# Attention with the weights applied to P before its transposition, V stationary in 64 columns, and the branches summed in PSUM channel-major

## The chip, the cores and the metric

The kernel runs on one core of one Trainium2 chip, as one launch. The metric is the device time of the launch in microseconds (us); lower is better. Inputs and outputs are float32.

## What is computed

The reference is a chain of a pooling and mLSTM block, an attention block with a compressed, a selected and a window branch ("NSA", 16 query heads, 4 key and value heads), a feed-forward block, an attention block with a window of 128 and sinks ("SWA", 16 query heads, 2 key and value heads), another feed-forward block and a norm, on 512 positions with 1024 channels. The change touches only the two attention blocks:

```python
    kc = compress(kc, cmp_pe[0], cmp_w1[0], cmp_w2[0])
    vc = compress(vc, cmp_pe[1], cmp_w1[1], cmp_w2[1])
    p_cmp = masked_softmax(s_cmp, cmask)
    o_cmp = jnp.einsum('bgrqc,bgcd->bgrqd', p_cmp.astype(vc.dtype), vc)
...
    o_win = banded_attention(q, kw, vw, WIN_LEN)
    o = gates[..., 0, None] * o_cmp + gates[..., 1, None] * o_slc + gates[..., 2, None] * o_win
    return from_q_groups(o) @ w_o
```

With 512 positions every block of keys is among the selected ones, so both the selected and the window branch are causal attention over all earlier keys, with different K and V. In SWA the denominator is `sum(exp(s - m)) + exp(sink - m)`, and there is one branch.

## The kernel before

The kernel is a hand-written program: each engine has its own instruction list, the engines wait on counting semaphores, and each engine works strictly in the order of its list. The projections run channel-major (channels on partitions, positions along the row) as triples of matmuls over a high and a low part of weights and activations (`XH`, `XL`, `WH`, `WL`); `linear("nsa_o")` and `linear("swa_o")` are the output projections behind the two attentions.

The attention works in **units**, `(c, pairs, m, i)`: `c` is a pair of heads, `pairs` how many such pairs a unit takes (2 for query blocks i = 0 and 1, 1 for i = 2 and 3; always 2 in SWA), `m` the branch (0 selected, 1 window; SWA only 0), `i` the block of 128 queries. NSA has 48 units (8, 8, 16 and 16 for i = 0 to 3), SWA 16 (4 for each i). A unit has i + 1 key tiles of 128 in NSA, and 1 (i = 0) or 2 in SWA. Unit v goes through these steps, each a function of one engine's list:

- TensorE `score(v)`: Q times K into two PSUM banks, one for each head `hh` of a pair (64 rows of the array each), and a mask added by a small matmul.
- VectorE `maxima(v)`: one reduction over both banks; in SWA two small operations more for the sink.
- ScalarE `exps(v)`: 2·pairs ACTIVATEs from PSUM into `PE_` in SBUF (query on partitions).
- TensorE `turn(v)`: the transpositions of P, 128x128 each, into two PSUM banks; then VectorE and ScalarE `evac(v)` copy one bank each to `PT_`.
- TensorE `output(v)`: P stationary (128 columns), V moving, 96 columns of which 64 are V and one is a column of ones, whose product is the sum of P.
- VectorE `output(v)`: reads that sum, forms gate over sum, and adds weight times product to the token-major accumulator `OA` (NSA), or scales (SWA).

The compressed branch is put into `OA` before that (`c_turn`, `c_out`). Behind the last unit, `attention_out` transposes `OA` on TensorE (32 transpositions), and ScalarE and VectorE make `XH` and `XL` from it. The lists run a unit's steps in a skewed order. TensorE: score(v+2), turn(v+1), output(v). ScalarE: exps(v+1), evac(v). VectorE: maxima(v+2), evac(v+1), output(v).

Of the kernel before, what the change touches and what calls it, by code (L numbers as in the profile page):

```python
# [57 lines left out]
for _name, _n in STAGES:  # L58
# [6 lines left out]
XST = [("in", 8), ("wo_pool", 8), ("wo_m", 8), ("nsa", 8), ("nsa_o", 8), ("gu0", 8), ("down0", FT),  # L65
       ("swa", 8), ("swa_o", 8), ("gu1", 8), ("down1", FT)]
# [15 lines left out]
NROW = 64  # L82

# [34 lines left out]
def build(nc, a):  # L118
    with ExitStack() as ctx:
# [29 lines left out]
        def carve(at, *shape):  # L149
# [48 lines left out]
        VS, VW = carve(o + 10240, NT, NG, 65), carve(o + 11280, NT, NG, 65)  # L198

        VN = 96  # L200
        v_rows = [arena[:, o + 10240 + 1040 * m:o + 10240 + 1040 * (m + 1) + VN - 65] for m in range(2)]
        v_pad = arena[:, o + 12320:o + 12352]
        o1 = o + 12352
        CW1 = [carve(o1 + 4096 * i, 16, 2 * P) for i in range(2)]
        OA = carve(o1, NT, 8, 2, DH)
# [13 lines left out]
        PTC = [carve(o1 + 10240 + 512 * i, 4, P) for i in range(2)]  # L219
# [12 lines left out]
        nmx, nmr, rec = four(122), four(138), four(4)  # L232
# [49 lines left out]
        cs_mm, cs_arg, cs_exp, cs_norm, cs_t, cs_tout, cs_o, cs_out = (  # L282
            sem(x) for x in ("cs_mm", "cs_arg", "cs_exp", "cs_norm", "cs_t", "cs_tout", "cs_o", "cs_out"))
        s_mm, nmax, p_exp, pt_mm, pt_d, pt_a, o_mm, o_done = (
            sem(x) for x in ("s_mm", "nmax", "p_exp", "pt_mm", "pt_d", "pt_a", "o_mm", "o_done"))
        oa_mm = sem("oa_mm")
# [6 lines left out]
        def psum(bank, n=S):  # L293
            return PS[:, bank, 0:n]
# [43 lines left out]
        def _(act):  # L338
# [192 lines left out]
            def c_tout(i):  # L531
                act.wait_ge(cs_t, i + 1)
                if i >= 2:
                    act.wait_ge(cs_o, 2 * (i - 1))
                nc.scalar.copy(PTC[i % 2], psum(6).rearrange("p (g t) -> p g t", g=NG)).then_inc(cs_tout, 1)

            def c_out(i):
                for gp in range(2):
                    act.wait_ge(cs_o, 2 * i + gp + 1)
                    nc.scalar.copy(OA[:, i, 4 * gp:4 * gp + 4].rearrange("p c a d -> p (c a d)"), psum(4 + gp)  # L540
                                   ).then_inc(cs_out, 1)
# [15 lines left out]
            c_out(0)  # L557
# [4 lines left out]
            c_out(1)  # L562
# [3 lines left out]
            c_out(2)  # L566
            c_tout(3)
            c_out(3)

            def attention(units, v0, swa):  # L570

                def exps(v):
# [22 lines left out]

                last = v0 + len(units)
# [5 lines left out]

            def attention_out(stage, n0):

                act.wait_ge(tile_used, W0[stage])
                for c in range(KT):
                    act.wait_ge(oa_mm, n0 + c + 1)
                    nc.scalar.copy(XH[:, c], psum(2 + c % 6)).then_inc(xh_ready, 1)
# [36 lines left out]
            attention_out("nsa_o", 0)  # L645
# [22 lines left out]
            attention_out("swa_o", KT)  # L668
# [19 lines left out]
        def _(dve):  # L688
# [258 lines left out]
            def behind_wo_m(k):  # L947
# [168 lines left out]
            def attention(units, v0, swa):  # L1116
# [26 lines left out]
                def output(v):  # L1143
                    c, pairs, m, i = units[v - v0]
                    dve.wait_ge(o_mm, v + 1)
                    o_ = PS[:, v % 2, 0:2 * pairs * VN].rearrange("p (h r x) -> p h r x", h=2, x=VN)
                    inv, total, w = (rec[:, n, :, 0:pairs] for n in range(3))
                    dst = OA[:, i, c:c + pairs].rearrange("p r h d -> p h r d")
# [618 lines left out]
```

## Time and profile before

| quantity | value |
|---|---|
| median of 3 runs | 1830.36 us (1829.05 to 1831.05) |
| profiled execution, its own time | 1830.13 us |
| its span | 1828.3 us |
| TensorE matmul busy | 1692.8 us (93%) |
| VectorE busy | 1047.2 us (57%) |
| ScalarE busy | 585.4 us (32%) |
| mean granted TensorE clock | 0.974 |

The span is the time from the first to the last instruction; the execution's own time has 1.8 us more around it. Busy is the time in which an engine has an instruction in work, not the share of its peak. The clock is the share of 2.4 GHz that was granted.

### The profile page before, as it was taken

Reading aid. Unit: us, or ns where it says so; the run is one execution under the profiler, and the core shown is the slowest. Engines: PE = TensorE matmul, PEld = TensorE weight load, DVE = VectorE, ACT = ScalarE, POOL = GpSimd, SP = SyncE. Lnnn points to the kernel's source line nnn. Section 1 sums busy time; section 2 is a strip of 40 time slices with the busy share of each in tenths; the row PEclk is TensorE's granted clock in tenths of the full one; section 3 lists DMA queues with packets and bytes.
Section 4 is the critical chain, followed back from the end, with each engine's and each line's share of the span. In section 5 each row is a group of like instructions: output and inputs, shape, how many; then the busy total and the mean of one; then the engine's idle time right before and its main releaser. Section 6 shows DMA issues by size and latency. Waiting matters only on the chain.

```text
span 1828.3 us, 20608 instructions
## 1 busy us (share of the span) xinstructions
PE 1692.8 (93%) x8180; PEld 1339.7 (73%) x8180; DVE 1047.2 (57%) x1503; ACT 585.4 (32%) x926; POOL 575.0 (31%) x244
## 2 busy tenths in 40 slices
PE   5899998979988889999999999998899999999996
PEld 4678646557767767778788887886678788887885
DVE  6991224475896467762655555447864555556444
ACT  4212333344311344443322222224343322222223
POOL 2344301125432200003344443443301444444443
PEclk9999999999988999999999999999899999999998
DMA  6222201104221100001223222222201222232231
GB/s 228 72 92 92 81 1 35 35 23 179 81 75 52 47 13 1 1 1 69 81 92 104 93 96 88 93 95 90 82 1 35 81 100 97 92 104 92 81 103 47
DMA packets 37567, 133.75 MB, mean 73 GB/s; under 512 B 4560, under 2 KB 4960, under 8 KB 36960
## 3 DMA queue, kind: packets, MB, share of 16 engines
q1 hardware_dynamic: 34992, 123.22, 19.3%
q10 hardware_dynamic: 2480, 9.22, 1.4%
q8 instruction: 65, 1.06, 0.2%
q14 instruction: 30, 0.25, 0.0%
HBM read 130.33 MB, written 2.10 MB: 72 GB/s over the span
## 4 chain that ended last, share of the span: by engine, by line
PE 78%; DVE 15%; ACT 3%; issue 2%; POOL 1%; ACTq 0%; DMA 0%; DVEq 0%; POOLq 0%
PE ps L1313 15%; PE ps L1315 15%; PE ps L1314 15%; PE ps L1572 5%; PE ps L1612 4%; PE ps L1614 4%; PE ps L1613 4%; PE ps L1540 3%; PE ps L1555 3%; PE ps L1340 2%; DVE sb_arena L776 2%; DVE sb_arena L796 1%; DVE sb_arena L1004 1%; PE ps L1544 1%; PE ps L1414 1%
## 5 line engine op out<-in xcount | busy, mean ns | idle before, releaser
L323 POOL TENSOR_TENSOR sb_w_lo<-sb_raw,sb_w_hi 128x1024 fp32r<-128x1024 f32 x227 | 556.8, 2453 | 1215.8 <-ACT sb_w_hi L357 1215.8
L1313 PE MATMUL ps<-sb_x_hi,sb_w_hi 128*128 128x512 f32 x1464 | 583.9, 399 | 63.4 <-DVE sb_arena L983 17.2
L1314 PE MATMUL ps<-sb_x_lo,sb_w_hi 128*128 128x512 f32 x1464 | 576.3, 394 | 0.0
L1315 PE MATMUL ps<-sb_x_hi,sb_w_lo 128*128 128x512 f32 x1464 | 576.0, 393 | 0.0
L357 ACT CAST sb_w_hi<-sb_raw 128x1024 fp32r<-128x1024 f32 x227 | 238.7, 1052 | 724.1 <-PE ps L1315 540.7
L1313 PEld LDWEIGHTS ps<-sb_x_hi,sb_w_hi 128*128 128x128 f32 x1464 | 278.9, 190 | 136.8 <-issue 20.5
L1315 PEld LDWEIGHTS ps<-sb_x_hi,sb_w_lo 128*128 128x128 f32 x1464 | 278.9, 191 | 59.6
L1314 PEld LDWEIGHTS ps<-sb_x_lo,sb_w_hi 128*128 128x128 f32 x1464 | 279.3, 191 | 57.9 <-issue 1.5
L1200 DVE TENSOR_TENSOR sb_x_lo<-sb_arena,sb_x_hi 128x512 fp32r<-128x512 f32 x44 | 97.6, 2229 | 117.3 <-ACT sb_x_hi L633 117.3
L1612 PE MATMUL ps<-sb_x_hi,sb_w_hi 128*128 128x512 f32 x352 | 139.1, 395 | 8.7 <-DVE sb_x_lo L1200 8.7
L1613 PE MATMUL ps<-sb_x_lo,sb_w_hi 128*128 128x512 f32 x352 | 138.7, 394 | 0.0
L1614 PE MATMUL ps<-sb_x_hi,sb_w_lo 128*128 128x512 f32 x352 | 138.4, 393 | 0.0
L1208 DVE TENSOR_TENSOR sb_arena<-ps,sb_rstd 128x512 f32<-128x512 f32 x44 | 30.4, 692 | 165.7 <-PE ps L1315 165.3
L1212 DVE SCALAR_TENSOR_TENSOR sb_arena<-sb_arena,sb_cols 128x512 f32<-128x512 f32 x44 | 119.9, 2725 | 1.6
L583 ACT ACTIVATE sb_arena<-ps,sb_small 128x256 f32<-128x256 f32 (+3 forms) x192 | 81.8, 498 | 87.0 <-DVE sb_small L1126 86.9
L1572 PE MATMUL ps<-sb_arena 128*128 128x96 f32 x864 | 105.3, 274 | 0.0
L1572 PEld LDWEIGHTS ps<-sb_arena 128*128 128x128 f32 x864 | 101.8, 193 | 0.0
L1612 PEld LDWEIGHTS ps<-sb_x_hi,sb_w_hi 128*128 128x128 f32 x352 | 67.1, 191 | 23.3 <-issue 9.5
L628 ACT ACTIVATE sb_arena<-sb_arena 128x512 f32<-128x512 f32 x44 | 27.8, 633 | 171.8 <-DVE sb_arena L1214 171.8
L1540 PE MATMUL ps<-sb_arena 64*128 64x256 f32 (+3 forms) x384 | 74.5, 466 | 3.9 <-issue 3.9
L1614 PEld LDWEIGHTS ps<-sb_x_hi,sb_w_lo 128*128 128x128 f32 x352 | 67.2, 191 | 14.3
L1613 PEld LDWEIGHTS ps<-sb_x_lo,sb_w_hi 128*128 128x128 f32 x352 | 67.2, 191 | 14.1
(234 smaller groups left out, 1608.3 us busy)
## 6 DMA issues: line engine op xcount, KB each, us to landing
sb_raw<-in_w SPq DMA_DIRECT2D x227, 512.0 KB, 3.2
sb_resid<-in_x SPq DMA_DIRECT2D x8, 256.0 KB, 6.0
sb_arena<-in_cmp_w1k ACTq DMA_DIRECT2D x1, 2048.0 KB, 9.5
sb_arena<-in_cmp_w1v ACTq DMA_DIRECT2D x1, 2048.0 KB, 15.3
out<-sb_resid SPq DMA_DIRECT2D x8, 256.0 KB, 2.1
sb_arena<-in_pool_w ACTq DMA_DIRECT2D x1, 1024.0 KB, 5.2
sb_arena<-in_invc ACTq DMA_DIRECT2D x1, 1024.0 KB, 7.2
sb_arena<-in_wg ACTq DMA_DIRECT2D x1, 768.0 KB, 8.4
```

The lines of the kernel that those rows point to most:

```text
L323: nc.gpsimd.tensor_tensor(WL[:, w % SPL], raw[:, w % RAW], WH[:, w % SPL].bitcast(F32), ALU.subtract).then_inc(tile_split, 1)
L357: nc.scalar.copy(WH[:, w % SPL], raw[:, w % RAW]).then_inc(hi_made, 1)
L1200: nc.vector.tensor_tensor(XL[:, f % 4], MID[:, f], XH[:, f % 4].bitcast(F32), ALU.subtract).then_inc(xl_ready, 1)
L1212: step.mark(nc.vector.scalar_tensor_tensor(CV[:, b], AP_[:, b, 1:1 + S], w[1], CV[:, b], ALU.mult, ALU.add))
L1313: mm(out, WH[:, s, k], XH[:, k], start=(k == 0), stop=False)
L1314: mm(out, WH[:, s, k], XL[:, k], start=False, stop=False)
L1315: ins = mm(out, WL[:, s, k], XH[:, k], start=False, stop=(k == KT - 1))
L1540: mm(s_[hh], QN[half, c + r, P * i:P * (i + 1)], K[half, k0:k0 + n], start=True, stop=False)
L1572: ins = mm(PS[:, v % 2, to:to + VN], PT_[:, v % 2, hh, p0:p0 + P], v_rows[0 if swa else m][:, at:at + VN], start=(n == 0), stop=(n == len( ...
L1612: mm(psum(k), WH[:, s, k], XH[:, x], start=(f == 0), stop=False)
L1613: mm(psum(k), WH[:, s, k], XL[:, x], start=False, stop=False)
L1614: ins = mm(psum(k), WL[:, s, k], XH[:, x], start=False, stop=(f == FT - 1))
```

## The change

The weight of a branch (gate over sum, or one over sum in SWA) is now multiplied into P while P is still query-major in SBUF. The sum comes from the exponential's accumulator output (`accum_out`). Then P is transposed, V (64 columns) is stationary and P moves, so that the product is channel-major; the two heads of a pair go to PSUM partitions 0 to 63 and 64 to 127. The compressed branch, the selected and the window branch add up in one PSUM region, from which ScalarE writes `XH` (`hidden_high`) and VectorE `XL` (`rest`). `OA`, `c_out`, `attention_out` and the column of ones are gone. The NSA region is emptied once for two units, the SWA region once for each.

```diff
# ScalarE
                             ins = nc.scalar.activation(PE_[:, v % 2, hh, n * r:n * (r + 1)],
                                                        PS[:, 2 + 2 * (v % 2) + hh, n * r:n * (r + 1)], ACT.Exp,
-                                                       bias=nmr[:, v % 4, hh, r:r + 1])
+                                                       bias=nmr[:, v % 4, hh, r:r + 1],
+                                                       accum_out=sums[:, v % 4, hh, r:r + 1])
                     ins.then_inc(p_exp, 1)
...
+                def hidden_high(u):
+                    c, pairs, m, i = units[per * u]
+                    act.wait_ge(o_mm, v0 + per * (u + 1))
+                    if u == 0:
+                        act.wait_ge(tile_used, W0["swa_o" if swa else "nsa_o"])
+                    nc.scalar.copy(XH[:, c:c + pairs, P * i:P * (i + 1)], PS[:, u % 2, 0:P * pairs].rearrange("p (r q) -> p r q", q=P)
+                                   ).then_inc(oh_ready, 1)
+
+                per, u0 = (1, len(NSA_UNITS) // 2) if swa else (2, 0)
                 last = v0 + len(units)
                 exps(v0)
                 for v in range(v0, last):
                     if v + 1 < last:
                         exps(v + 1)
                     evac(v)
+                    if v > v0 and (v - v0) % per == 0:
+                        hidden_high((v - v0) // per - 1)
+                hidden_high(len(units) // per - 1)
...
# VectorE
-                def output(v):
...
+                def weight(v):
                     c, pairs, m, i = units[v - v0]
+                    dve.wait_ge(p_exp, v + 1)
+                    total, out = sums[:, v % 4, :, 0:pairs], wn[:, v % 4, :, 0:pairs]
+                    inv = tot[:, :, 0:pairs]
                     if swa:
...
+                        nc.vector.reciprocal(out, inv).then_inc(w_ready, 1)
                     else:
...
+                        nc.vector.tensor_tensor(out, inv, g, ALU.mult).then_inc(w_ready, 1)
+                    dve.wait_ge(w_ready, v + 1)
+
+                def scale(v):
+                    c, pairs, m, i = units[v - v0]
+                    n = P * len(key_tiles(i, swa))
+                    for hh in range(2):
+                        for r in range(pairs):
+                            p = PE_[:, v % 2, hh, n * r:n * (r + 1)]
+                            ins = nc.vector.tensor_scalar(p, p, wn[:, v % 4, hh, r:r + 1], None, ALU.mult)
+                    ins.then_inc(p_scaled, 1)
+
+                def rest(u):
+                    c, pairs, m, i = units[per * u]
+                    at = slice(P * i, P * (i + 1))
+                    dve.wait_ge(oh_ready, u0 + u + 1)
+                    nc.vector.tensor_tensor(XL[:, c:c + pairs, at], PS[:, u % 2, 0:P * pairs].rearrange("p (r q) -> p r q", q=P),
+                                            XH[:, c:c + pairs, at].bitcast(F32), ALU.subtract).then_inc(merged, 1)
 
                 last = v0 + len(units)
                 maxima(v0)
                 maxima(v0 + 1)
+                weight(v0)
+                scale(v0)
                 evac(v0)
                 for v in range(v0, last):
+                    if v + 1 < last:
+                        weight(v + 1)
+                        scale(v + 1)
                     if v + 2 < last:
                         maxima(v + 2)
                     if v + 1 < last:
                         evac(v + 1)
-                    output(v)
...
+                    if (v + 1 - v0) % per == 0:
+                        rest((v - v0) // per)
...
# TensorE
                 def turn(v):
                     c, pairs, m, i = units[v - v0]
-                    pe.wait_ge(p_exp, v + 1)
+                    pe.wait_ge(p_scaled, v + 1)
...
+                    if not swa and m == 0:
+                        for r in range(pairs):
+                            mm(PS[:, u % 2, P * r:P * (r + 1)], BDV[:, c // 4, 2 * ((c + r) % 2):2 * ((c + r) % 2) + 2].rearrange(
+                               "p r d -> p (r d)"), PTC[i][:, (c + r) // 2], start=(r == 0), stop=False)
                     js = key_tiles(i, swa)
...
+                    V = (VS, VW)[m]
+                    for n, j in enumerate(js):
+                        for hh in range(2):
+                            g = hh if swa else 2 * (c // 4) + hh
+                            pt = PT_[:, v % 2, hh, 0:P * pairs * len(js)].rearrange("p (r j q) -> p j r q", r=pairs, q=P)
+                            ins = mm(PS[DH * hh:DH * hh + DH, u % 2, 0:P * pairs].rearrange("p (r q) -> p r q", q=P), V[:, j, g],
+                                     pt[:, n], start=(n == 0 and swa), stop=(n == len(js) - 1 and (swa or m == 1)))
                     ins.then_inc(o_mm, 1)
```

VectorE's list of the kernel before, in NSA at query block 3, two units in a row (L1126 is `maxima`, L1141 `evac`, L1160 to L1166 `output`):

```order
L1126 TENSOR_REDUCE sb_small<-ps 128x2 [waits s_mm,o_done]
L1141 COPY sb_arena<-ps 128x512 [waits o_mm,pt_mm]
L1160 RECIPROCAL sb_small<-ps 128x2 [waits o_mm]
L1162 TENSOR_TENSOR sb_small<-sb_small,sb_arena 128x2 [waits dve_step]
L1166 SCALAR_TENSOR_TENSOR sb_arena<-ps,sb_small,sb_arena 128x64 [waits dve_step]
L1166 SCALAR_TENSOR_TENSOR sb_arena<-ps,sb_small,sb_arena 128x64
```

Here the last three steps wait for TensorE alone. VectorE's list of the changed kernel at the same place, at the last two units of NSA (L1129 is `evac`, L1163 `rest`, L1143 and L1145 `weight`, L1154 `scale`):

```order
L1129 COPY sb_arena<-ps 128x512 [waits o_mm,pt_mm]
L1163 TENSOR_TENSOR sb_x_lo<-ps,sb_x_hi 128x128 [waits oh_ready]
L1143 RECIPROCAL sb_small<-sb_small 128x2 [waits p_exp]
L1145 TENSOR_TENSOR sb_small<-sb_small,sb_arena 128x2 [waits dve_step]
L1154 TENSOR_SCALAR sb_arena<-sb_arena,sb_small 128x512 [waits w_ready]
L1154 TENSOR_SCALAR sb_arena<-sb_arena,sb_small 128x512
```

Two waits of VectorE for ScalarE are new: `p_exp` ahead of the weight, and `oh_ready` ahead of the rest. ScalarE's list of the changed kernel at query block 3 (L570 is `exps`, L582 `evac`, L589 `hidden_high`):

```order
L582 COPY sb_arena<-ps 128x512 [waits o_mm,pt_mm]
L589 CAST sb_x_hi<-ps 128x128 [waits o_mm]
L570 ACTIVATE sb_arena,sb_small<-ps,sb_small 128x512 [waits pt_mm,nmax]
L570 ACTIVATE sb_arena,sb_small<-ps,sb_small 128x512
L582 COPY sb_arena<-ps 128x512 [waits o_mm,pt_mm]
```

The cast for a region of two units stands behind the exponentials and the copy of the following unit.

## Rows read from the trace of the kernel before

**Rows 1.** The page's part on the chain that ended last, by engine
```profile
PE 78%; DVE 15%; ACT 3%; issue 2%; POOL 1%; ACTq 0%; DMA 0%; DVEq 0%; POOLq 0%
```

**Rows 2.** Timeline, one unit of NSA at query block 3: start, us, engine, line
```profile
788.55 1.23 DVE L1126 TENSOR_REDUCE sb_small<-ps 128x2 f32<-128x1024 f32 x1 [0.47 <-PE ps L1544]
789.17 1.92 PE L1572 MATMUL ps<-sb_arena 128*128 128x96 f32 x16
789.81 1.26 ACT L583 ACTIVATE sb_arena<-ps,sb_small 128x512 f32<-128x512 f32 x2 [2.18 <-DVE sb_small L1126]
790.97 0.58 ACT L594 COPY sb_arena<-ps 128x512 f32<-128x512 f32 x1
791.02 1.13 PE L1540 MATMUL ps<-sb_arena 64*128 64x512 f32 x4
791.13 0.17 DVE L1160 RECIPROCAL sb_small<-ps 128x2 f32<-128x2 f32 x1 [0.75 <-PE ps L1572]
791.53 0.48 DVE L1166 SCALAR_TENSOR_TENSOR sb_arena<-ps,sb_small,sb_arena 128x64 f32<-128x64 f32 x2
792.20 1.04 PE L1555 MATMUL ps<-sb_ident,sb_arena 128*128 128x128 f32 x8
792.47 1.23 DVE L1126 TENSOR_REDUCE sb_small<-ps 128x2 f32<-128x1024 f32 x1 [0.47 <-PE ps L1544]
```

**Rows 3.** The chain in order of time: successive units, query blocks 1 and 2
```profile
687.95 1.76 PE ps L1572 x16
692.29 1.76 PE ps L1572 x16
...
722.10 1.31 PE ps L1572 x12
725.14 1.31 PE ps L1572 x12
```

**Rows 4.** Timeline, one unit of SWA with two key tiles
```profile
1343.66 1.23 DVE L1129 TENSOR_REDUCE sb_small<-ps 128x4 f32<-128x1024 f32 x1 [1.16 <-PE ps L1544]
1345.40 0.20 ACT L580 ACTIVATE sb_small<-sb_small 128x4 f32<-128x4 f32 x1 [2.43 <-DVE sb_small L1133]
1345.51 1.55 ACT L583 ACTIVATE sb_arena<-ps,sb_small 128x256 f32<-128x256 f32 x4
1348.22 1.22 DVE L1129 TENSOR_REDUCE sb_small<-ps 128x4 f32<-128x1024 f32 x1 [1.16 <-PE ps L1544]
```

**Rows 5.** Groups by form, query block 0 (660 to 676 us), then block 2 (719 to 757 us)
```profile
L583 ACT ACTIVATE sb_arena<-ps,sb_small 128x128 f32<-128x128 f32 x24 | 6.8, 368 | 7.3 <-DVE sb_small L1126 7.3
L1126 DVE TENSOR_REDUCE sb_small<-ps 128x4 f32<-128x512 f32 x6 | 4.2, 692 | 1.2 <-PE ps L1544 0.9
...
L583 ACT ACTIVATE sb_arena<-ps,sb_small 128x384 f32<-128x384 f32 x26 | 13.7, 577 | 20.9 <-DVE sb_small L1126 20.9
```

**Rows 6.** Two lines with TENSOR_SCALAR in SBUF: duration in ns, min/median/max
```profile
L1210 DVE TENSOR_SCALAR sb_arena<-sb_arena,sb_cols x44: 545/546/549, 889.3 to 1677.5; 128x512 f32<-128x512 f32 x44
L939 DVE TENSOR_SCALAR sb_arena<-sb_arena,sb_mv,sb_rv x4: 401/403/1375, 403.9 to 405.8; 128x256 f32<-128x256 f32 x4
```

**Rows 7.** Timeline: the ends of the compressed branch, and of the NSA attention
```profile
650.09 3.68 PE L1493 MATMUL ps<-sb_arena 128*128 128x256 f32 x8 [0.67 <-ACT sb_arena L535]
654.49 0.49 PE L1540 MATMUL ps<-sb_arena 64*128 64x128 f32 x4 [0.72 <-issue]
...
815.99 1.23 DVE L1126 TENSOR_REDUCE sb_small<-ps 128x2 f32<-128x1024 f32 x1 [0.47 <-PE ps L1544]
...
828.26 0.48 PE L1313 MATMUL ps<-sb_x_hi,sb_w_hi 128*128 128x512 f32 x1
```

**Rows 8.** The chain: full-height float32 matmuls with 512 moving columns
```profile
265.85 7.07 PE ps L1340 x16
```

**Rows 9.** Stretches: window, length, busy us (count) of PE, PEld, DVE, ACT, POOL, clock, DMA
```profile
636.00:650.00 14.00, 8.15 (x52) 6.63 (x50) 8.32 (x16) 5.81 (x10) 2.35 (x1) 1.00 0.11 37
650.00:656.00 6.00, 5.19 (x24) 3.53 (x24) 0.06 (x1) 1.21 (x3) 0.00 (x0) 0.72 0.00 0
...
763.00:820.00 57.00, 56.39 (x434) 44.33 (x434) 37.94 (x89) 25.84 (x45) 0.00 (x0) 1.00 0.00 1
1320.00:1335.00 15.00, 12.99 (x96) 9.68 (x96) 8.40 (x26) 7.82 (x30) 0.00 (x0) 0.80 0.00 0
```

More of the change, by code:

```diff
@@ L82 @@
 NROW = 64
+MERGED = {"nsa_o": [17 + c for c in range(KT)], "swa_o": [24 + 13 + c // 2 for c in range(KT)]}
 POOL_TILES = [(2,), (3,), (4, 5), (6, 7)]
@@ L197, in build @@
         KS, KW = carve(o + 8192, 2, S), carve(o + 9216, 2, S)
[L198 to L202, printed above, removed]
+        VS, VW = carve(o + 10240, NT, NG, DH), carve(o + 11264, NT, NG, DH)
         o1 = o + 12352
         CW1 = [carve(o1 + 4096 * i, 16, 2 * P) for i in range(2)]
-        OA = carve(o1, NT, 8, 2, DH)
         XB = [carve(o1 + 8192 + 2048 * i, 16, NG, CP) for i in range(2)]
@@ L218, in build @@
         SX = [carve(o1 + 8192 + 512 * i, HQ, CP) for i in range(2)]
-        PTC = [carve(o1 + 10240 + 512 * i, 4, P) for i in range(2)]
+        PTC = [carve(o1 + 512 * i, 4, P) for i in range(NT)]
         assert o2 + 4416 <= NA
@@ L231, in build @@
         four = lambda at: small[:, at:at + 16].rearrange("p (v h r) -> p v h r", h=2, r=2)
-        nmx, nmr, rec = four(122), four(138), four(4)
+        nmx, nmr, wn, sums = four(122), four(138), four(4), four(20)
+        tot = small[:, 36:40].rearrange("p (h r) -> p h r", r=2)
         esk, ske = four(60), four(76)
@@ L532, in c_tout @@
                 act.wait_ge(cs_t, i + 1)
[L533 to L541, printed above, removed]
+                nc.scalar.copy(PTC[i], psum(6).rearrange("p (g t) -> p g t", g=NG)).then_inc(cs_tout, 1)
             def values_out(n):
@@ L601, in attention @@
                     evac(v)
[L603 to L608, printed above, removed]
+                    if v > v0 and (v - v0) % per == 0:
+                        hidden_high((v - v0) // per - 1)
+                hidden_high(len(units) // per - 1)
             def residual_squares(stage, q):
@@ L1181, in attention @@
                         evac(v + 1)
-                    output(v)
-            def attention_out(stage, n0):
-                for c in range(KT):
-                    dve.wait_ge(oa_mm, n0 + c + 1)
-                    lo(stage, c, psum(2 + c % 6))
+                    if (v + 1 - v0) % per == 0:
+                        rest((v - v0) // per)
             def ffn(layer):
@@ L1486, in c_turn @@
                 ins.then_inc(cs_t, 1)
-            def c_out(i):
-                pe.wait_ge(cs_tout, i + 1)
-                for n in range(4):
-                    if i >= 1 and n % 2 == 0:
-                        pe.wait_ge(cs_out, 2 * (i - 1) + n // 2 + 1)
-                    ins = mm(PS[:, 4 + n // 2, 256 * (n % 2):256 * (n % 2) + 256], PTC[i % 2][:, n],
-                             BDV[:, n // 2].rearrange("p r d -> p (r d)"), start=True, stop=True)
-                    if n % 2 == 1:
-                        ins.then_inc(cs_o, 1)
             t0 = T0["nsa"]
@@ L1585, in attention @@
                     output(v)
-            def attention_out(stage, n0, units):
-                pe.wait_ge(o_done, units)
-                for c in range(KT):
-                    if c >= 6:
-                        pe.wait_ge(xl_ready, X0[stage] + c - 5)
-                    for i in range(NT):
-                        ins = nc.tensor.transpose(PS[:, 2 + c % 6, P * i:P * (i + 1)], OA[:, i, c].rearrange("p a d -> p (a d)"),
-                                                  ident[:])
-                    ins.then_inc(oa_mm, 1)
             def ffn(layer, q):
```

85 lines of the change are left out of this document (23 added, 62 removed).

## The prediction

> **What bounds the kernel now.** I read the chain that ended last first: 78% of it is TensorE [rows 1]. Then the stretches of the attention: from 763 to 820 us TensorE is busy for 56.39 of 57 us, VectorE for 37.94, ScalarE for 25.84, at full clock [rows 9]. Then the timeline of one unit, to see what each engine waits for. In NSA at query block 3 a unit takes 3.92 us (788.55 to 792.47), and TensorE fills it: output, score, transpositions, output again. VectorE waits 0.47 us for the score and 0.75 us for the output [rows 2]. ScalarE's exponentials end at 791.07 and TensorE starts their transposition at 792.20, so there are 1.1 us of slack on that path [rows 2]. The unit is 4.34 us at block 1 and 3.04 us at block 2 [rows 3], 4.56 us in SWA [rows 4], and about 2.6 us at block 0 (24 exponentials, four to a unit, in 16 us [rows 5]). So TensorE sets the pace, and the other two engines fit behind it because their steps of different units overlap: VectorE never waits for ScalarE.
>
> **What the change does to TensorE.** The 16 passes of an output at block 3 (two for each of 8 float32 matmuls) take 1.76 to 1.92 us [rows 2]. Now there are 8 matmuls of 128 moving columns, where there were 8 of 96; at block 1 there are 4 of 256 for 8 of 96. A pass of 512 columns takes 0.44 us (7.07 over 16 [rows 8]), so one of 128 takes 0.11 us, and the new outputs cost 1.76 us at blocks 1 and 3, the same as before, if the two 64-column halves take turns. Whether the halves run at once no row shows. The nearest is the score, which uses the array in two halves of 64 rows: 4 passes of 512 columns in 1.13 us [rows 2], where 4 full ones would take 1.77 [rows 8]. By that the outputs may come down to about 1 us. Bounds for a unit of block 3 on TensorE: 3.1 to 4.0 us (with 0.1 us for one more change of the array's shape, as output to score takes today: 789.17 to 791.02 for 16 passes of 0.11 [rows 2]). I take neither, because TensorE is no longer what decides.
>
> **The new loop between VectorE and ScalarE.** VectorE's list is now weight(v+1), scale(v+1), maxima(v+2), evac(v+1), rest. The weight of v+2 is the next item, and it needs exps(v+2), which need maxima(v+2), which stand directly ahead. So one unit costs, in series: reduction, exponentials, weight, scaling. Before, the exponentials ran beside VectorE's other work. At block 3, from one reduction's start to the next:
>
> - reduction to the start of the exponentials: 788.55 to 789.81, 1.26 us; two exponentials 1.26 us [rows 2];
> - the accumulator outputs. No row shows one. Lower bound 0 for each ACTIVATE. Upper bound 0.3: the overlap of neighbours lost (two lone ACTIVATEs would not overlap by 0.1) and a small ACTIVATE of 0.20 us [rows 4]. The small one takes only 0.11 of ScalarE's time before the next starts (1345.40 to 1345.51 [rows 4]), so I take 0.2: 0.40 for two;
> - hop 0.06; weight, two small operations, 0.40 (791.13 to 791.53, where reciprocal and product stand today [rows 2]);
> - scaling. TENSOR_SCALAR in SBUF takes 546 ns for 512 columns and 403 for 256, both with two operands per partition [rows 6]: 0.56 ns a column above 260 ns. With one operand I take 200 + 0.56n, and 0.08 of overlap between neighbours (two of 0.28 take 0.48 [rows 2]): 0.82 for two of 512. Bounds: 0.06 less, or 0.14 more, for each.
>
> Sum 4.20 us. VectorE's evac fits into the wait for the exponentials.
>
> Every second unit the rest comes on top. VectorE waits for ScalarE's cast, which stands behind the exponentials and the copy of the next unit: the copy ends 0.48 us after the exponentials (790.97 + 0.58 against 791.07 [rows 2]), a 128x128 cast some 0.3, a hop, the subtraction some 0.3, less the hop that is saved: 0.93 us, 0.47 for a unit. So block 3 comes to 4.67 us against 3.92: **+0.75**. In the same way:
>
> - Block 2: 0.99 + 1.05 + 0.40 + 0.46 + 0.67, and 0.42 for the rest: 3.99 against 3.04, +0.95. (The exponentials are 0.53 each on average, 13.7 over 26 [rows 5]; the reduction lies halfway between 0.69 [rows 5] and 1.23 [rows 2].)
> - Block 1, four exponentials: 1.26 + 1.55 + 0.80 + 0.46 + 1.05, and 0.6: 5.72 against 4.34, +1.38.
> - Block 0: 0.72 + 1.13 + 0.80 + 0.46 + 0.77, and 0.5: 4.38 against 2.6, +1.78.
> - SWA with two key tiles: 1.74 to the first small ACTIVATE and 0.11 for it, 1.55 for the exponentials [rows 4], then 0.80 + 0.46 + 1.05, and a whole rest of 1.21 for every unit: 6.92 against 4.56, +2.36. For its four first units, with one key tile, I take +2.0.
>
> Sum: 16 × 0.75 + 16 × 0.95 + 8 × 1.38 + 8 × 1.78 + 12 × 2.36 + 4 × 2.0 = 12.0 + 15.2 + 11.0 + 14.2 + 28.3 + 8.0 = **+88.7 us**.
>
> **What is saved.** The last compressed output holds the path from 650.09 to the first score at 654.49: −4.4 us [rows 7]; the three earlier ones lie in waits of TensorE for VectorE (busy 8.15 of 14 us before 650 [rows 9]), so they count nothing. At the end of NSA, 12.3 us pass from the last reduction (815.99) to the projection (828.26) [rows 7]. Now it is 4.3 to the end of the scaling, 0.9 transposition, 0.8 copy, 0.9 to 1.9 output, 0.4 cast, 0.4 subtraction: about 8.2, −4. SWA likewise −3. Together −11. The 32 compressed matmuls inside the units cost 0.22 us each on TensorE, beside its new idle time. The memsets taken away are nothing on the path. Projections and feed-forward blocks stay as they are.
>
> Net +78 on the profiled execution's 1830.13 us, which is 0.2 us from the median of the runs: 1908. I forecast **1905 us**.
>
> **The rivals.**
>
> *TensorE was the bound and is relieved (faster).* If VectorE's loop closed within a TensorE unit, outputs that run side by side would save up to 0.9 us in each of 48 + 12 larger units, some 40 to 50 us, and the ends 11 more: about 1775. It decides where the loop falls below 3.92 us at block 3 and 3.04 at block 2. With free accumulators and the cheapest scaling it is 3.68 + 0.47 and 3.05 + 0.42, still above. It needs in addition that a rest costs nothing, and block 0 and SWA stay far above even then. Chance 3%. The Trainium skill speaks for this rival: TensorEngine Tiling (Array Packing), section Performance Considerations, says that a stationary operand of 64 columns allows two column tiles at once, up to twice as fast; by that rule alone the outputs would fall to half. The same page, Key Properties, says that a change of the tiling mode drains the engine, which would take a part back; the trace shows neither for columns.
>
> *The two effects cancel.* The loop would have to cost 11 us instead of 89, so 0.14 us a unit. Chance 2%.
>
> *Accumulator and scaling are nearly free.* There are 192 exponentials and 192 scalings: −38 us without the first price, −11 with the low scaling, so down to 1857. Chance of 1840 to 1865: 7%.
>
> *The clock falls.* TensorE will be busy for 3.1 to 4.0 of 4.67 us at block 3, and for 3.8 to 4.7 of 6.9 in SWA (4.56 today, less 0.9 or plus 0.1). In 636 to 650 us it was busy 58% and kept 2.4 GHz, and right after that it had a mean of 0.72, that is, part of the time at 1.2 GHz [rows 9]. Should it stay at 1.2 GHz in SWA and in parts of NSA, a unit there takes twice TensorE's work, 6.2 to 8.0 us at block 3 against 4.67. In all of block 3 that is 25 to 55 us; I take 45 in the whole: 1950. Chance of more than 1940: 12%.
>
> **How the numbers follow.** The loop with the prices above has 76% (1865 to 1940). The bounds give 1857 (both low) and 1954 (accumulator 0.3: +19, scaling high: +27). The range 1865 to 1940 leaves out about 24%, so I widen it to **1860 to 1945** for 8 in 10. A difference of 0.2% (3.7 us) is about what a measurement of this kernel can tell. Faster 0.03, same 0.02, slower 0.95.
>
> **What the profile after would show.** VectorE's L1143 or L1137 idle, released by ScalarE's L570, in every unit; L1163 released by L589. Reductions 4.7 us apart at block 3, 4.0 at block 2, 5.7 at block 1, 6.9 in SWA. TensorE idle ahead of the transpositions L1532, released by VectorE's L1154. ACTIVATEs of 128x512 further apart than 0.58 us. TensorE's share in the attention down to 65 to 85%. I am wrong if TensorE still fills its units, if L1154 of 512 columns takes under 0.4 us, or if the granted clock goes to 1.2 GHz for tens of us.

## The result and the profile after

| | median of 4 runs | range |
|---|---|---|
| before | 1830.63 us | 1829.05 to 1831.05 |
| after | 1899.29 us | 1889.41 to 1903.76 |

The ratio is 1.0368, with a 95% interval of 1.0348 to 1.0388: the change costs 69 us. The forecast was 1905 us, with a range of 1860 to 1945.

The page of the profiled execution (span 1896.4 us, against 1828.3), part 1 and part 4, the chain by engine. Of each engine it shows busy time, share of the span and instructions.
```profile
PE 1688.0 (89%) x7940; PEld 1294.4 (68%) x7940; DVE 1075.0 (57%) x1571; ACT 601.2 (32%) x1134; POOL 576.1 (30%) x244
...
PE 67%; DVE 20%; ACT 6%; issue 4%; POOL 1%; ACTq 0%; DMA 0%; DVEq 0%; POOLq 0%
```
TensorE is busy about as long as before (1688.0 for 1692.8 us), but its share of the chain fell from 78% [rows 1] to 67%. The chain now goes through VectorE and ScalarE.

The timeline at query block 3 (start, us, engine, line) shows the loop, one unit with a rest and one without. L1114 is `maxima`, L570 `exps`, L589 `hidden_high`, L1163 `rest`, L1143 `weight`, L1154 `scale`, L1532 `turn`, L1553 `output`, L1517 `score`.
```profile
841.76 1.22 DVE L1114 TENSOR_REDUCE sb_small<-ps 128x2 f32<-128x1024 f32 x1
...
842.92 1.09 PE L1553 MATMUL ps<-sb_arena 128*64 128x128 f32 x16
843.01 0.69 ACT L570 ACTIVATE sb_arena<-ps,sb_small 128x512 f32<-128x512 f32 x1 [2.00 <-DVE sb_small L1114]
843.60 0.19 ACT L570 ACTIVATION_READ_ACCUMULATOR sb_arena<-ps,sb_small 128x1 f32 x1
843.69 0.68 ACT L570 ACTIVATE sb_arena<-ps,sb_small 128x512 f32<-128x512 f32 x1
...
844.82 0.28 ACT L589 CAST sb_x_hi<-ps 128x128 fp32r<-128x128 f32 x1
845.13 0.29 DVE L1163 TENSOR_TENSOR sb_x_lo<-ps,sb_x_hi 128x128 fp32r<-128x128 f32 x1 [1.42 <-ACT sb_x_hi L589]
845.34 0.16 DVE L1143 RECIPROCAL sb_small<-sb_small 128x2 f32<-128x2 f32 x1
845.73 0.88 DVE L1154 TENSOR_SCALAR sb_arena<-sb_arena,sb_small 128x512 f32<-128x512 f32 x2
846.53 1.22 DVE L1114 TENSOR_REDUCE sb_small<-ps 128x2 f32<-128x1024 f32 x1
846.67 1.09 PE L1532 MATMUL ps<-sb_ident,sb_arena 128*128 128x128 f32 x8 [1.38 <-DVE sb_arena L1154]
...
849.26 0.17 DVE L1143 RECIPROCAL sb_small<-sb_small 128x2 f32<-128x2 f32 x1 [0.78 <-ACT sb_arena L570]
...
850.46 1.22 DVE L1114 TENSOR_REDUCE sb_small<-ps 128x2 f32<-128x1024 f32 x1
```
Read it against [rows 2], where reductions are 3.92 us apart and TensorE never stops. Here they are 4.77 us apart where a rest stands between (841.76 to 846.53), and 3.93 where none does (846.53 to 850.46). TensorE waits 1.38 us for the scaling before it can transpose. ScalarE waits 2.00 us for the maxima. VectorE waits for ScalarE at the weight (0.78) and at the rest (1.42). Nobody is full: from 820 to 865 us the busy times of PE, PEld, DVE, ACT and POOL are
```profile
820.00:865.00 45.00, 34.71 (x312) 23.11 (x313) 31.86 (x67) 20.08 (x55) 0.00 (x0) 1.00 0.01 1
```
That is 77% of the time for TensorE, where [rows 9] had 99%. The list of waits (engine, what waits, what released it: us in total, times, longest) names the same four places:
```profile
ACT sb_arena L570 <- DVE sb_small L1114: 113.8, 48, 3.6
PE ps L1532 <- DVE sb_arena L1154: 75.0, 54, 3.4
DVE sb_x_lo L1163 <- ACT sb_x_hi L589: 69.5, 40, 3.2
DVE sb_small L1143 <- ACT sb_arena L570: 18.6, 23, 1.7
```
In SWA the loop is 6.34 us long, against 4.56 [rows 4]. Timeline of one unit with two key tiles (L1117 is its `maxima`):
```profile
1415.41 1.22 DVE L1117 TENSOR_REDUCE sb_small<-ps 128x4 f32<-128x1024 f32 x1
1419.96 0.42 DVE L1163 TENSOR_TENSOR sb_x_lo<-ps,sb_x_hi 128x256 fp32r<-128x256 f32 x1 [2.32 <-ACT sb_x_hi L589]
...
1421.75 1.22 DVE L1117 TENSOR_REDUCE sb_small<-ps 128x4 f32<-128x1024 f32 x1
```

**Where the 68.1 us of the span went.** I measured between VectorE's reductions, which both kernels have:

| stretch | before | after | difference |
|---|---|---|---|
| start to the first reduction of the compressed branch | 606.60 | 604.41 | −2.2 |
| compressed branch, to the first reduction of a unit | 49.34 | 51.56 | +2.2 |
| NSA units, first to last reduction | 160.05 | 203.2 | +43.1 |
| last reduction to the projection | 12.27 | 10.43 | −1.8 |
| projection to the first reduction of SWA | 489.44 | 488.63 | −0.8 |
| SWA units, first to last reduction | 62.48 | 89.57 | +27.1 |
| last reduction to the projection | 13.08 | 12.53 | −0.6 |
| the rest | 435.04 | 436.08 | +1.0 |

All of the loss is in the two attentions, +70.2 us of loop.

### The profile page after: what moved, and what is told of

The parts are those of the page before. It is cut to its first block, busy times and chain, and to the rows that moved or that the text cites. A ratio compares the mean times of both kernels' runs of the same rounds, so it can differ in the third digit from the quotient of the medians.

```text
span 1896.4 us, 20294 instructions
## 1 busy us (share of the span) xinstructions
PE 1688.0 (89%) x7940; PEld 1294.4 (68%) x7940; DVE 1075.0 (57%) x1571; ACT 601.2 (32%) x1134; POOL 576.1 (30%) x244
## 4 chain that ended last, share of the span: by engine, by line
PE 67%; DVE 20%; ACT 6%; issue 4%; POOL 1%; ACTq 0%; DMA 0%; DVEq 0%; POOLq 0%
PE ps L1305 15%; PE ps L1307 15%; PE ps L1306 15%; PE ps L1584 4%; PE ps L1585 4%; PE ps L1586 4%; ACT sb_arena L570 3%; DVE sb_arena L1154 2%; DVE sb_small L1114 2%; DVE sb_arena L767 1%; PE ps L1332 1%; DVE sb_arena L787 1%; DVE sb_arena L992 1%; PE ps L1532 1%; PE ps L1517 1%
## 5 line engine op out<-in xcount | busy, mean ns | idle before, releaser
L1532 PE MATMUL ps<-sb_ident,sb_arena 128*128 128x128 f32 x432 | 68.5, 303 | 75.0 <-DVE sb_arena L1154 75.0
L570 ACT ACTIVATE sb_arena<-ps,sb_small 128x256 f32<-128x256 f32 (+3 forms) x192 | 93.7, 497 | 113.9 <-DVE sb_small L1114 113.8
L1532 PEld LDWEIGHTS ps<-sb_ident,sb_arena 128*128 128x128 f32 x432 | 51.8, 153 | 85.4 <-DVE sb_arena L1154 85.4
L1517 PE MATMUL ps<-sb_arena 64*128 64x256 f32 (+3 forms) x384 | 81.9, 509 | 3.9 <-issue 3.9
```

What stands on the lines that cost most here:

```text
L1517: mm(s_[hh], QN[half, c + r, P * i:P * (i + 1)], K[half, k0:k0 + n], start=True, stop=False)
L1532: ins = nc.tensor.transpose(PS[:, 6 + hh, P * n:P * (n + 1)], PE_[:, v % 2, hh, P * n:P * (n + 1)], ident[:])
```

## The experiments

Each was timed against the kernel before on the same chip (whose medians there were 1828.84, 1830.52 and 1829.99 us). "NSA" and "SWA" below are the distances from first to last reduction, as in the table.

### e1: the rest one unit later

```diff
                     if v + 2 < last:
                         maxima(v + 2)
+                    if v > v0 and (v - v0) % per == 0:
+                        rest((v - v0) // per - 1)
                     if v + 1 < last:
                         evac(v + 1)
-                    if (v + 1 - v0) % per == 0:
-                        rest((v - v0) // per)
...
+                rest(len(units) // per - 1)
```

> The changed kernel, only VectorE's rest(u) is taken one loop later, between maxima and evac of the next unit, so that the cast it waits for is done. My theory (VectorE and ScalarE take turns, and the wait for the cast is part of the loop): the units that carry a rest lose what they have over those that do not, 4.77 - 3.93 = 0.84 us at block 3, 4.05 - 3.31 = 0.74 at block 2, about 1 us at blocks 0 and 1 and in all 16 units of SWA: 8 x 0.84 + 8 x 0.74 + 24 x 1.0 = 37 us, so about 1862 us, and all units of block 3 stand 3.9 to 4.0 us apart. Rival (the wait for the cast only fills time in which the exponentials or TensorE would be waited for anyway): within 8 us of 1899.

Measured: 1855.87 us (1848.41 to 1857.80), ratio 1.0134 [1.0109, 1.0160]. NSA 179.0, SWA 74.8. Timeline at block 3:
```profile
813.88 1.22 DVE L1114 TENSOR_REDUCE sb_small<-ps 128x2 f32<-128x1024 f32 x1
...
817.01 0.88 DVE L1154 TENSOR_SCALAR sb_arena<-sb_arena,sb_small 128x512 f32<-128x512 f32 x2
817.81 1.22 DVE L1114 TENSOR_REDUCE sb_small<-ps 128x2 f32<-128x1024 f32 x1
...
818.94 0.28 DVE L1163 TENSOR_TENSOR sb_x_lo<-ps,sb_x_hi 128x128 fp32r<-128x128 f32 x1
```
The rest no longer waits, and all reductions are 3.93 us apart. 43 of the 69 us are gone with the place of one subtraction. In the traces 24.2 of them are in the units of NSA, 14.7 in those of SWA and 4.2 at the two ends; the rest's terms in the prediction come to 23.0 and 19.4. So the wait at the rest was real, 0.84 us a rest at block 3 (4.77 less 3.93) and 1.08 us a unit in SWA (6.34 less 5.26) for 1.21. About 2.5 of the 24.2 us are not the rest's: two distances of block 1 that hold none, 5.97 and 5.91 us in the changed kernel, are 4.69 here. What stays is the loop itself, 3.93 at block 3, 3.32 at block 2 and 5.26 in SWA, for 3.92, 3.04 and 4.56 before.

### e2: no accumulator output

```diff
-                                                       bias=nmr[:, v % 4, hh, r:r + 1],
-                                                       accum_out=sums[:, v % 4, hh, r:r + 1])
+                                                       bias=nmr[:, v % 4, hh, r:r + 1])
...
+                step.mark(nc.vector.memset(small[:, 20:36], 1.0))
+                step.wait()
                 maxima(v0)
```

> The changed kernel without the accumulator outputs: the sums are not taken, the weights are made from ones set by a memset, so the results are not normalised. ScalarE has no accumulator reads. My theory, with the price as the trace after shows it (ACTIVATEs of 128x512 0.68 us apart instead of 0.58, so 0.1 each, in series in each unit): 192 x 0.1 = 19 us less, about 1880 us. With the price that the prediction took (0.2) it would be 38 us less, 1861. Rival (the reads lie beside other work): within 4 us of 1899.

Measured: 1880.39 us (1879.54 to 1880.76), ratio 1.0274 [1.0257, 1.0291]. NSA 190.0 and SWA 83.3, so 13.2 and 6.3 us less. Two exponentials:
```profile
834.93 1.26 ACT L570 ACTIVATE sb_arena<-ps,sb_small 128x512 f32<-128x512 f32 x2 [2.68 <-DVE sb_small L1113]
```
They take 1.26 us again, as in [rows 2], so the second, which takes 0.68, starts 0.58 us behind the first; with accumulator outputs it is 0.68 (843.01, 843.69 above). So 192 outputs cost 19.5 us, **0.10 us each**. The record of its own (0.19 us) overlaps its neighbours for half its length. The prediction took 0.2.

### e3: output matmuls head by head

```diff
-                    for n, j in enumerate(js):
-                        for hh in range(2):
+                    for hh in range(2):
+                        for n, j in enumerate(js):
```

> The changed kernel, but the output's matmuls go head by head (all key tiles of the one, then all of the other) instead of in turn, so that neighbours use the same 64 columns of the array. My theory: the two halves then no longer run side by side and a unit's output of block 3 takes about 1.75 instead of 0.9 us, but TensorE has idle time ahead of each transposition (0.3 to 1.4 us a unit at block 3, 2.3 in SWA), so that little of it reaches the end: 1900 to 1915 us. Rival A (TensorE still sets the pace): 0.85 us more for each of some 60 units, 1950 us. Rival B (order does not matter for the halves): outputs as short as before, no change.

Measured: 1904.10 us (1900.31 to 1907.40), ratio 1.0405 [1.0384, 1.0426]. The output at block 3:
```profile
840.79 1.58 PE L1553 MATMUL ps<-sb_arena 128*64 128x128 f32 x16
```
16 passes take 1.58 us head by head and 1.09 with the heads in turn (842.92 above). At full width I would expect 1.77, an estimate from the 0.44 us of a pass with 512 columns [rows 8]; the 1.92 of [rows 2] are passes of 96 columns. So the two column halves do work side by side. The Trainium skill, TensorEngine Tiling (Array Packing), sections Theoretical Speedup and Performance Considerations, says that a stationary operand of 64 columns lets two column tiles run at once, up to twice as fast; the trace agrees as far as 1.09 us for some 1.77.

Where the moving operand has 256 columns (blocks 0 and 1, and SWA), a head has 2 or 4 passes in a row instead of 8, and the order makes no difference. An output of block 1, first in the changed kernel, then head by head:
```profile
705.24 1.08 PE L1553 MATMUL ps<-sb_arena 128*64 128x256 f32 x8
```
```profile
704.52 1.09 PE L1553 MATMUL ps<-sb_arena 128*64 128x256 f32 x8
```
At block 2 (6 passes a head) it is 0.88 against 1.15 us. So this edit lengthens the outputs of blocks 2 and 3 alone.

Half a microsecond more in each unit of block 3 hardly moves the whole: NSA is 204.6 us for 203.2 and SWA 89.5 for 89.6. The medians are 5 us apart, with ranges that overlap (the changed kernel's spans 14 us). TensorE is not what sets the pace here.

### e4: useless work against the clock

```diff
-                    pe.wait_ge(p_scaled, v + 1)
                     if v >= 1:
                         pe.wait_ge(pt_d, v)
                         pe.wait_ge(pt_a, v)
+                    for _ in range(4 if pairs == 2 else 0):
+                        mm(psum(6, 3 * P), identb[:], masks[:].rearrange("p a b -> p (a b)"), start=True, stop=True)
+                    pe.wait_ge(p_scaled, v + 1)
```

> The changed kernel with four matmuls of no use (bf16, 384 columns, into the bank that the transpositions overwrite) ahead of the wait for the scaled P in all units with two pairs of heads (blocks 0 and 1 of NSA, all of SWA), where the trace after shows a granted clock of 0.58 to 0.98. My theory (VectorE and ScalarE set the loop, whatever TensorE's clock): the clock in those units rises to about 1.0 and the time falls by 0 to 8 us, 1891 to 1899. Rival (the lower clock is a main cost of the change): 20 us less or more, under 1880.

Measured: 1893.39 us (1892.67 to 1894.62), ratio 1.0348 [1.0332, 1.0363]. The clock did fall in the changed kernel. Stretches of it in NSA and SWA (window, length, busy PE, PEld, DVE, ACT, POOL, then the clock):
```profile
656.00:680.00 24.00, 17.50 (x117) 10.93 (x118) 13.87 (x50) 11.01 (x55) 0.00 (x0) 0.77 0.00 0
...
1360.00:1440.00 80.00, 58.13 (x365) 33.66 (x366) 47.18 (x143) 36.12 (x152) 0.00 (x0) 0.79 0.00 1
```
and of the kernel with the useless matmuls:
```profile
1420.00:1440.00 20.00, 15.52 (x120) 8.67 (x116) 11.72 (x33) 9.32 (x38) 0.00 (x0) 1.00 0.00 1
```
NSA went from 203.2 to 201.0 and SWA from 89.6 to 88.4. The higher clock gives back 3.4 us in the units (6 us in the medians, with ranges that overlap). It is not back at 1.00 everywhere: 0.85 from 656 to 680 us, 1.00 from there to 720, and 0.94 from 1360 to 1440. As far as this shows, the clock is a small part of the loss, since most of TensorE's half-speed work fits into its waiting time.

### e5 and e6: one more unit of skew, without and with the late rest

```diff
# ScalarE
                 exps(v0)
+                exps(v0 + 1)
                 for v in range(v0, last):
-                    if v + 1 < last:
-                        exps(v + 1)
                     evac(v)
+                    if v + 2 < last:
+                        exps(v + 2)
...
# VectorE (TensorE: score(v0 + 2) and score(v + 3) in the same way)
+                maxima(v0 + 2)
...
-                    if v + 2 < last:
-                        maxima(v + 2)
+                    if v + 3 < last:
+                        maxima(v + 3)
```
e6 has e1's edit besides.

> The changed kernel with one more unit of skew: TensorE's list is score(v+3), turn(v+1), output(v), VectorE's weight(v+1), scale(v+1), maxima(v+3), evac(v+1), ScalarE's evac(v), exps(v+2), so that the exponentials of a unit run beside the weighting of the one before. The rest keeps its place. My theory: units without a rest come down to about what TensorE or VectorE have to do (3.3 to 3.5 us at block 3 instead of 3.93), but each rest still waits for a cast that stands behind exponentials of a later unit, so that these units keep 4.3 us or more and SWA, with a rest in each, about 6: about 1850 us. Rival (the loop was set by TensorE or by the accumulators): no change, 1890 to 1900.

> As e5_deep, and the rest taken one loop later as in e1_late_rest. My theory: VectorE no longer waits for ScalarE, and the units come to TensorE's own work with the outputs side by side: 3.4 us at block 3, 2.9 at 2, 3.9 at 1, 2.7 at 0, and 4.1 in SWA (VectorE's work), against 3.92, 3.04, 4.34, 2.6 and 4.56 of the kernel before, and the ends are 5 us shorter: 1806 us, faster than the kernel before by 1.3%. Rival (a lower limit of its own, such as the transfer of P through PSUM): 1840 to 1860.

Measured: e5 1884.22 us (1880.84 to 1885.55), ratio 1.0292 [1.0275, 1.0309], NSA 189.9, SWA 81.6. e6 **1806.54 us** (1804.96 to 1808.72), ratio 0.9872 [0.9857, 0.9886], NSA 147.1, SWA 57.8.

e5 missed what I expected by far. Its timeline at block 3 shows why:
```profile
824.36 0.59 ACT L582 COPY sb_arena<-ps 128x512 f32<-128x512 f32 x1 [1.47 <-PE ps L1534]
...
824.84 0.69 ACT L570 ACTIVATE sb_arena<-ps,sb_small 128x512 f32<-128x512 f32 x1
...
826.18 0.27 ACT L589 CAST sb_x_hi<-ps 128x128 fp32r<-128x128 f32 x1
...
826.48 0.29 DVE L1164 TENSOR_TENSOR sb_x_lo<-ps,sb_x_hi 128x128 fp32r<-128x128 f32 x1 [1.18 <-ACT sb_x_hi L589]
826.69 0.16 DVE L1144 RECIPROCAL sb_small<-sb_small 128x2 f32<-128x2 f32 x1
...
828.01 1.09 PE L1534 MATMUL ps<-sb_ident,sb_arena 128*128 128x128 f32 x8 [1.39 <-DVE sb_arena L1155]
...
829.14 0.59 ACT L582 COPY sb_arena<-ps 128x512 f32<-128x512 f32 x1 [2.69 <-PE ps L1534]
```
The exponentials no longer wait for the maxima, and the weight no longer waits for them. But the cast stands behind the exponentials of v+2, and these stand behind ScalarE's copy of v, which needs the transpositions of v, which need the scaling of v. The rest, which waits for the cast, then stands ahead of the scaling of v+1. With the rest in its old place this is a loop across three engines: two units of block 3 take 8.19 us (4.40 and 3.79), for 8.70 before this edit and 7.86 in e1. The two waits cover each other: taking one away gives 43 us (e1), the other 15 us (e5), both 93 us (e6). These are differences of medians. In the traces, units and ends together, they are 43.1, 13.8 and 88.6 us. (The ends have to be taken in: with one more unit of skew the last reduction comes a unit earlier, and what is behind it is longer, 12.7 and 17.7 us in e5 for 10.4 and 12.5.)

e6 at the same place, where the chain that ended last runs through TensorE alone; first a piece of that chain in order of time, then two reductions of the timeline, then a stretch with its busy times and clock (L1520 `score`, L1535 `turn`, L1556 `output`):
```profile
777.74 1.01 PE ps L1535 x8
778.98 1.02 PE ps L1556 x16
780.00 1.06 PE ps L1520 x4
781.28 0.88 PE ps L1535 x8
```
```profile
781.31 1.23 DVE L1115 TENSOR_REDUCE sb_small<-ps 128x2 f32<-128x1024 f32 x1 [0.33 <-PE ps L1524]
...
784.50 1.23 DVE L1115 TENSOR_REDUCE sb_small<-ps 128x2 f32<-128x1024 f32 x1 [0.17 <-PE ps L1524]
```
```profile
745.00:795.00 50.00, 49.87 (x453) 32.79 (x452) 45.12 (x100) 29.89 (x84) 0.00 (x0) 1.00 0.01 2
```
TensorE is full again, the reductions are 3.19 and 3.53 us apart, and VectorE's waits are for the score, as before the change. This is the first rival of the prediction, in which the relieved TensorE makes the kernel faster. Its mechanism is real and needs the loops opened first. VectorE is now at 90%, so little more is to be had behind it.

Against the kernel before, the medians are 24 us apart. In the traces 20.5 us of the difference lie in the two attentions (13.0 and 4.7 in the units, 3.0 at their ends, less 0.2 in the compressed branch), and 5.3 us lie ahead of the compressed branch, where both kernels do the same (last section).

### e7 and e8: is TensorE the bound of e6?

e7 is e6 with e4's useless matmuls; e8 is e6 with e3's order.

> As e6_deep_late, with the four matmuls of no use ahead of the wait for the scaled P in units with two pairs of heads. If TensorE has become the bound, they cost up to 0.65 us in each of 32 units, 10 to 20 us: 1816 to 1826. If the clock still falls there, they may pay for themselves: 1800 to 1806.

> As e6_deep_late, with the output's matmuls head by head as in e3_heads_apart. My theory: now TensorE sets the pace, so that outputs which do not run side by side cost what they are longer, 0.6 to 0.85 us in some 60 units, 35 to 50 us, 1840 to 1855, where the same edit cost 5 us in the changed kernel. Rival (the halves run one after the other in either order, and e3_heads_apart cost little because nothing changed): no difference from e6_deep_late.

Measured: e7 1816.99 us (1816.20 to 1819.52), ratio 0.9930 [0.9915, 0.9945]; e8 1819.53 us (1815.92 to 1819.93), ratio 0.9937 [0.9923, 0.9952]. The same useless work that gave back 3.4 us in the units of the changed kernel costs 10.1 us in those of e6: NSA 154.7 for 147.1, SWA 60.3 for 57.8. Head by head costs 8.7 us in the units here (NSA 154.5, SWA 59.0), for 1.4 there, with block 3 at 3.66 and 3.89 us for 3.19 and 3.53. Both say that TensorE is what e6's NSA waits for. The medians of e8 and e6 are 13 us apart; 5.4 us of that lie ahead of the compressed branch in the traces (its first reduction starts at 606.63 and 601.26 us).

e8 missed its 1840 to 1855 because I took all outputs of some 60 units to be 0.6 to 0.85 us longer. They are 0.49 us longer at block 3 and 0.27 at block 2, and not at all where a head has 2 or 4 passes (e3): in block 1 of NSA the distances of e8 are those of e6.

### e9: the clock in the compressed branch

On e6, with 16 useless matmuls ahead of the compressed turns 1 and 2:
```diff
             def c_turn(i):
+                for _ in range(16 if i in (1, 2) else 0):
+                    mm(psum(4, 3 * P), identb[:], masks[:].rearrange("p a b -> p (a b)"), start=True, stop=True)
                 pe.wait_ge(cs_norm, i + 1)
```

> Against the kernel with the deeper skew and the late rest (1806.5 us). Ahead of the compressed turns 1 and 2 TensorE gets 16 useless bf16 matmuls of 384 columns each (about 2.6 us at full clock), into a bank that is free there; their results are read by nobody. Theory: in the changed kernels the granted clock falls to 0.54 to 0.88 between 620 and 650 us because TensorE lost its compressed outputs there, and that costs 3.7 us of the distance from the first to the fourth reduction of this branch (41.3 us, against 37.5 before). Then the second and third distance come to about 14.0 and 13.3 us for 16.3 and 14.6, and the time to 1802 to 1804. Rival: the distance grew for another reason (the order of TensorE's list), and the useless work in front of the turn only adds to it: 1806 to 1812.

Measured: 1805.16 us (1804.90 to 1805.92), ratio 0.9864 [0.9849, 0.9879]. The second, third and fourth of the branch's reductions over scores, in the kernel before, in e6 and in e9:
```profile
616.90 0.76 DVE L1050 TENSOR_REDUCE sb_small<-ps 128x8 f32<-128x256 f32 x2
630.89 0.76 DVE L1050 TENSOR_REDUCE sb_small<-ps 128x8 f32<-128x256 f32 x2 [3.02 <-PE ps L1475]
644.13 0.76 DVE L1050 TENSOR_REDUCE sb_small<-ps 128x8 f32<-128x256 f32 x2 [3.02 <-PE ps L1475]
```
```profile
611.58 0.76 DVE L1039 TENSOR_REDUCE sb_small<-ps 128x8 f32<-128x256 f32 x2
627.90 0.76 DVE L1039 TENSOR_REDUCE sb_small<-ps 128x8 f32<-128x256 f32 x2 [5.36 <-PE ps L1470]
642.54 0.75 DVE L1039 TENSOR_REDUCE sb_small<-ps 128x8 f32<-128x256 f32 x2 [4.44 <-PE ps L1470]
```
```profile
615.15 0.76 DVE L1039 TENSOR_REDUCE sb_small<-ps 128x8 f32<-128x256 f32 x2
629.16 0.76 DVE L1039 TENSOR_REDUCE sb_small<-ps 128x8 f32<-128x256 f32 x2 [3.02 <-PE ps L1470]
642.38 0.75 DVE L1039 TENSOR_REDUCE sb_small<-ps 128x8 f32<-128x256 f32 x2 [3.02 <-PE ps L1470]
```
The second and third distance are 13.99 and 13.24 us before, 16.32 and 14.64 in e6, 14.01 and 13.22 in e9, with VectorE's wait back at 3.02. The clock from 620 to 640 us is 1.00 before, 0.77 in e6, 1.00 in e9. So the forecast of 14.0 and 13.3 for this stretch held. The time expected (1802 to 1804) was missed by 1 us; the median is 1.4 us below e6's, and the intervals of the two ratios overlap, so the medians do not tell the two apart. Stretches ahead of the branch differ by more than this between executions (below), so the distances decide. Counted from the first reduction of the branch to the end, e9's trace is 2.7 us shorter than e6's.

### e10: the accumulator output where ScalarE is hidden

e6 with e2's edit.

> The deeper skew and the late rest, without the accumulator output (the sums are set to one, so the results are not normalised). Theory: with this skew TensorE sets the pace at query blocks 2 and 3, and VectorE in SWA, and ScalarE is hidden behind both; so the 192 accumulator outputs, which cost 19 us in the changed kernel as it was, cost under 4 us here: 1803 to 1807. Rival: ScalarE is still part of a loop that decides, and they cost 0.1 us each as before: 1785 to 1790.

Measured: 1807.48 us (1804.16 to 1809.88), ratio 0.9870 [0.9853, 0.9887]; NSA 147.0, SWA 57.5. The 192 accumulator outputs that cost 19.5 us in the changed kernel cost 0.4 us in the units of e6. ScalarE is off the path there.

## Why the prediction was right, and where its steps missed

The mechanism held: TensorE stopped being the bound, and a loop reduction, exponentials, weight, scaling, reduction took its place, with a rest waiting for ScalarE on top. Each kind of wait named in advance is in the trace, though not in every unit as it was put: VectorE waits for the exponentials ahead of a weight 24 times in 64 units (23 times at L1143, once at L1137), as behind a rest they are done. e1, e5 and e6 show that these two waits are the cause: with both gone the same operations are faster than the kernel before. That the forecast lay only 6 us above the measured median is in part luck. By the spans the loop was put 18.5 us too high (+88.7 for +70.2) and the savings 11 us too high (−11 for about 0, with the compressed branch at +2.2), and the forecast of 1905 was set 3 us below its own sum of 1908.

| distance of reductions, us | before | predicted | measured | of it without the rest (e1) |
|---|---|---|---|---|
| block 3 | 3.92 | 4.67 | 4.35 (3.93 and 4.77) | 3.93 |
| block 2 | 3.04 | 3.99 | 3.68 (3.31 and 4.05) | 3.32 |
| block 1 | 4.34 | 5.72 | 5.54 (4.68 to 5.97) | 4.69 |
| block 0 | 2.6 | 4.38 | about 4.4 (3.46 to 5.21) | 3.46 |
| SWA, two key tiles | 4.56 | 6.92 | 6.34 | 5.26 |

- **The accumulator output** was the step mis-sized most: 0.2 us each was taken, 0.10 measured (e2), 19 us less over 192. That is the size of the loop's whole error, but not its place: without it the prediction for NSA would be 3.5 us too low and that for SWA 2.8 us too high, and the two cancel.
- **The scaling** was right: 0.80 us from its start to the next reduction's at block 3 (845.73 to 846.53), for 0.82.
- **The rest** was 0.84 us at block 3 (4.77 less 3.93) for 0.93, 1.09 at block 1 (5.77 less 4.68) for 1.2, and 1.08 in SWA for 1.21.
- **Block 1** came out near its forecast although its four accumulator outputs were priced 0.4 us too high: two of its distances without a rest are 5.97 and 5.91 us instead of 4.68. There the clock was down (0.66 from 710 to 715 us), the output and the score ran at half speed, and the maxima had to wait for the score. With e4's useless matmuls these distances are 4.68 and 5.77 throughout.
- **The compressed output at −4.4 us** failed, for −3.5 at the place itself and +2.2 for the branch. The end of the branch did get shorter, from 11.81 us (644.13 to 655.94) to 8.30, but the clock fell in the two rounds ahead of it, because TensorE had lost its work there. In the trace of the changed kernel the distance from the first to the fourth reduction is 5.7 us longer than before, in e6 3.7, and e9 got the 3.7 back with useless work. The other 2 us are not in the trace of any variant: the second distance is 18.11 us in the changed kernel alone, and 16.3 to 16.5 in the others without e9's useless work. The claim that the three earlier outputs "count nothing" was wrong for this reason: they kept the clock up.
- **The ends at −4 and −3 us** gave −1.8 and −0.6. At the end of NSA two things were missing from the sum, the clock and a wait. The clock was 0.59 from 865 to 869 us, so the last outputs, of two units, took 3.22 us for 32 passes:
```profile
865.68 3.22 PE L1553 MATMUL ps<-sb_arena 128*64 128x128 f32 x32
```
  In e1 the same 32 passes take 1.97 us at a clock of 1.00. There the last scaling does not stand behind a rest either, and the end of NSA is 7.98 us, near the 8.2 of the forecast. At the end of SWA the clock was 0.63 from 1448 to 1462 us.
- **TensorE's own work** was left between 3.1 and 4.0 us a unit at block 3; the halves run side by side, and in e6 the unit closes at 3.36 on average.
- **The rival of the clock** came true in its premise (0.77 to 0.83 in parts of NSA, 0.79 in SWA) and not in its price: I had 45 us for it, e4 gave 3.4 back in the units. Its sign, 1.2 GHz for tens of us, did appear: a mean of 0.79 over the 80 us of SWA is some 34 us at 1.2 GHz, an estimate. The sign does not tell the rival from the forecast, as TensorE was waiting anyway.
- **Slips in the working.** The 1.76 us of an output are in [rows 3], at block 1; [rows 2] has 1.92 at block 3. The two bounds start from different numbers: from 1905 they would be 1855 and 1951, from 1908 1858 and 1954. Neither changes the outcome.

## What to carry to other kernels

When work is moved from an accumulator behind a matmul to the operand in front of it, look at what each engine's next item waits for: two engines that released each other once in a unit now do so twice, and one more unit of skew has to be given to every step in the loop at once. Two waits in one loop cover each other, so judge a reordering only with both moved. Work on an engine with slack is free until it is on the loop: the same accumulator outputs cost 19 us in one order and 0.4 in another. The version to keep is e9 or e6, about 24 us (1.3%) faster than the kernel before.

## What the runs showed of the hardware

- An exponential with an accumulator output leaves a second record on ScalarE, ACTIVATION_READ_ACCUMULATOR of 0.19 to 0.24 us, and delays the next ACTIVATE by 0.10 us.
- Two column halves of the array run float32 matmuls side by side. 16 passes of 128 columns take 1.09 us when the halves alternate and 1.58 with 8 passes of one half ahead of 8 of the other. With 6 and 6 it is 0.88 and 1.15 us. With 4 passes of 256 columns for each half the order makes no difference (1.08 and 1.09).
- Taking work from TensorE can cost time elsewhere. Between 620 and 640 us the granted clock was 1.00 before, 0.83 after and 0.77 in e6; 2.8 us of useless matmuls in each of two rounds brought it back to 1.00, and the stage from 16.32 and 14.64 us to 14.01 and 13.22.
- Identical work ahead of the change does not always take the same time. The 128 matmuls that precede the compressed branch start at 576.12 us before and at 570.79 in e6; the other traces lie between 570.57 and 576.20, in no order of the variants. Before, and in e6:
```profile
576.12 14.45 PE L1448 MATMUL ps<-sb_arena 128*128 128x128 f32 x128
```
```profile
570.79 14.45 PE L1443 MATMUL ps<-sb_arena 128*128 128x128 f32 x128
```
The projection just ahead of this starts at 562.29 us before and at 557.21 in e6, and runs at half speed (0.63 us a matmul, then 0.39) for 5 to 6 us in both. So nearly all of the difference lies further ahead, and no run here shows its cause. A difference of 5 us between two traces of this program says nothing until the stretch is named.
